# Running sums of stick-breaking attention taken out of PSUM in two parts, background matmuls budgeted by columns, softplus blocks folded two at a time

### What is the reference?

```python
for blk in range(L // SB_BLOCK):                      # 16 blocks of 128 queries
    logits = einsum('bqhd,bkhd->bhqk', q[:, q0:kend], k[:, :kend]) * scale
    mask = ki < qi
    log_fail = where(mask, log_sigmoid(-logits), 0.0)
    between = cumsum(log_fail, axis=3, reverse=True) - log_fail   # from the newest key back
    w = where(mask, exp(log_sigmoid(logits) + between), 0.0)
    outs.append(einsum('bhqk,bkhd->bqhd', w, v[:, :kend]))
```

### Which lines change?

A sum over more than 8 blocks (query groups 3 and 2) now leaves `ps[4]` twice: once when block c = 8 has been folded (rows 8 and up are complete then) and once at c = 0 (rows 0 to 7). Each part has its own `carry` buffer and its own DMAs; a sum of 8 blocks or fewer uses a third buffer. PE folds a block with c < 8 of such a sum only after the first copy (`part_out`). Folding starts when two blocks are ready, not four. The background of a phase-0 step is given by `room`: three times the block's width less 60 columns, less the columns of the folds and of the SSD pieces of the same step; before it was twice the width, whatever else the step did.

```diff
@@ -230,7 +230,8 @@
                 for idx in range(nblk):
                     c = nblk - 1 - idx
                     i = c - 4 * Q
-                    blocks.append(dict(hp=hp, Q=Q, u=u, idx=idx, c=c, i=i, q0=max(i, 0) * 128, slot=base + c, n=nblk))
+                    blocks.append(dict(hp=hp, Q=Q, u=u, idx=idx, c=c, i=i, q0=max(i, 0) * 128, slot=base + c, n_blocks=nblk,
+                                       part=int(nblk > 8 and c < 8), closes=c == 0 or (nblk > 8 and c == 8)))
                 base += nblk
             for ph in range(2):
                 tl = [dict(T, ph=ph) for T in blocks]
@@ -240,7 +241,6 @@
                     groups.append(tl[k_:k_ + st_])
     slot_prev, wt_prev = {}, {}
     for n, T in enumerate(tasks):
-        T["blocks"] = T["n"]
         T["n"] = n
     for n, T in enumerate(tasks):
         if T["ph"] == 0:
@@ -263,11 +263,21 @@
     def folds(seq, n, atleast):
 
         ready = [T for T in unfolded if T["n"] <= n - (3 if T["i"] >= 0 else 2)]
-        if len(ready) < atleast and not any(T["c"] == 0 for T in ready):
+        if len(ready) < atleast and not any(T["closes"] for T in ready):
             return
         for T in ready:
             unfolded.remove(T)
             seq.append(T)
+
+    def room(T, folding, m):
+
+        w = 512 - T["q0"]
+        cols = 3 * w - 60
+        if folding:
+            cols -= 240 + sum(min(280, 532 - X["q0"]) for X in folding)
+        for n, c, g in m:
+            cols -= {"scores": 280, "yoff": 530, "state": 530, "diag": 600, "tr": 1100}.get(n, 0) if not idle(n, c) else 0
+        return cols
 
     P.steps = []
     ex = []
@@ -294,7 +304,7 @@
                 S.need_qk[T["n"]] = []
                 need(S.need_qk[T["n"]], ("qk", T["hp"], T["Q"], 1))
                 need(S.need_qk[T["n"]], ("qk", T["hp"], T["c"] // 4, 1))
-                folds(S.folds, T["n"], 4)
+                folds(S.folds, T["n"], 2)
                 unfolded.append(T)
         while first and ph == 1 and late:
             S.mask_a.append(late.pop(0))
@@ -334,9 +344,9 @@
             T["age"] = 0
             late.append(T)
         if grp and ph == 0:
-            bg_step(S.bg_f, grp[0]["hp"], 2 * (512 - grp[0]["q0"]) + (512 if first else 0))
-            if queue:
-                run_micro(S.micro_f, queue.pop(0))
+            m = queue.pop(0) if queue else []
+            bg_step(S.bg_f, grp[0]["hp"], room(grp[0], S.folds, m) + (512 if first else 0))
+            run_micro(S.micro_f, m)
     P.tail_micro, P.tail_bg = [], []
     while queue:
         run_micro(P.tail_micro, queue.pop(0))
@@ -522,7 +532,7 @@
     nc.sbuf_base, nc.sbuf_top = mC
     ssdn = sb("ssdn", [128, D])
     spt = sb("spt", [128, NSLOT, 2, 512], BF16)
-    carry = [sb("carry%d" % u, [128, 256], BF16) for u in range(2)]
+    carry = [sb("carry%d" % i, [128, 256], BF16) for i in range(3)]
     wtb = [sb("wtb%d" % i, [128, 2, 512], BF16) for i in range(NWT)]
     ogst = [sb("ogst%d" % i, [128, 512], BF16) for i in range(2)]
     sz = [sb("sz%d" % i, [128, 1024], BF16) for i in range(2)]
@@ -584,7 +594,7 @@
     tap0, tapped, silued = sig("tap0"), sig("tapped"), sig("silued")
     dt_act, dt_dve = sig("dt_act"), sig("dt_dve")
     logits, weighed, masked, valued = sig("logits"), sig("weighed"), sig("masked"), sig("valued")
-    d_fold, d_carry = sig("d_fold"), [sig("d_carry%d" % u) for u in range(2)]
+    d_fold, d_carry, part_out = sig("d_fold"), [sig("d_carry%d" % i) for i in range(3)], sig("part_out")
     og_out = sig("og_out")
     d_og = [sig("d_og%d" % i) for i in range(2)]
     d_chunk = [[sig("d_%s%d" % (n, i)) for n in ("xsc", "bct", "btk", "sz")] for i in range(2)]
@@ -618,6 +628,10 @@
 
     def heads(ap):
         return ap.rearrange("p (h d) -> p h d", h=8)
+
+    def carry_of(T):
+
+        return 2 * T["part"] if T["n_blocks"] > 8 else 1
 
     def sp_ap(T):
         return spt[:, T["slot"], :, T["q0"]:512]
@@ -839,7 +853,7 @@
             if X["i"] >= 0:
                 pe.wait_ge(*masked.at(X["n"]))
             if T["idx"] > 0:
-                pe.wait_ge(*d_carry[T["u"]].at((T["hp"], T["Q"], 3)))
+                pe.wait_ge(*d_carry[carry_of(T)].at((T["hp"], T["Q"], 3)))
             for a_ in range(2):
                 ins = e.matmul(ps[b0 + a_][:, q0:512], lhsT=CB(CI_NEGGE), rhs=sap[:, a_, :], start=opens, stop=not opens,
                                skip_group_check=True)
@@ -852,6 +866,8 @@
             if T["idx"] == 0:
                 take(4, ("fold", hp, Q))
                 pe.wait_ge(*d_fold.at(0))
+            if T["part"]:
+                pe.wait_ge(*part_out.at((hp, Q)))
             pe.wait_ge(*weighed.at(T["n"]))
             if T["i"] >= 0:
                 pe.wait_ge(*masked.at(T["n"]))
@@ -863,9 +879,9 @@
                     x = 2 * a_ + half_
                     ins = e.matmul(ps[4][32 * x:32 * x + 32, lo - 256 * half_:256], lhsT=fold[:, c, :],
                                    rhs=spt[:, T["slot"], a_, lo:hi], start=T["i"] == (1 if half_ == 0 else 3),
-                                   stop=(c == 0), skip_group_check=True)
-            if c == 0:
-                ins.then_inc(*filled[4].up(("fold", hp, Q)))
+                                   stop=T["closes"], skip_group_check=True)
+            if T["closes"]:
+                ins.then_inc(*filled[4].up(("fold", hp, Q, c)))
 
         unit_at = {(u.kind, u.x, u.g, u.kd): u for u in P.units}
         for S in P.steps:
@@ -1410,12 +1426,16 @@
 
         def folded(seq):
             for T in seq:
-                if T["c"] == 0:
-                    hp, Q, u = T["hp"], T["Q"], T["u"]
-                    dve.wait_ge(*filled[4].at(("fold", hp, Q)))
+                if T["closes"]:
+                    hp, Q, k = T["hp"], T["Q"], carry_of(T)
+                    dve.wait_ge(*filled[4].at(("fold", hp, Q, T["c"])))
                     if (hp, Q) not in ((0, 3), (0, 0)):
-                        dve.wait_ge(*d_carry[u].at(carry_before(hp, Q) + (3,)))
-                    e.tensor_copy(out=carry[u][:], in_=ps[4][:, 0:256]).then_inc(*emptied[4].v.up(("fold", hp, Q)))
+                        dve.wait_ge(*d_carry[k].at(carry_before(hp, Q) + (3,)))
+                    ins = e.tensor_copy(out=carry[k][:], in_=ps[4][:, 0:256])
+                    if T["c"]:
+                        ins.then_inc(*part_out.up((hp, Q)))
+                    else:
+                        ins.then_inc(*emptied[4].v.up(("fold", hp, Q)))
 
         for S in P.steps:
             ssd(S.drain)
@@ -1743,13 +1763,17 @@
             ssd(S.drain)
             ssd(S.micro_a)
             for T in S.folds:
-                if T["c"] == 0:
-                    hp, Q, u, n = T["hp"], T["Q"], T["u"], T["blocks"]
-                    sp.wait_ge(*emptied[4].at(("fold", hp, Q)))
+                if T["closes"]:
+                    hp, Q, c, k = T["hp"], T["Q"], T["c"], carry_of(T)
+                    end = T["n_blocks"] - 1 if c or T["n_blocks"] <= 8 else 8
+                    if c:
+                        sp.wait_ge(*part_out.at((hp, Q)))
+                    else:
+                        sp.wait_ge(*emptied[4].at(("fold", hp, Q)))
                     for x in range(4):
                         a_, q_ = x // 2, 256 * (x % 2)
-                        e.dma_start(out=spt[127:128, T["slot"]:T["slot"] + n - 1, a_, q_:q_ + 256],
-                                    in_=carry[u][32 * x:32 * x + n - 1, :]).then_inc(*d_carry[u].up((hp, Q, x), 16))
+                        e.dma_start(out=spt[127:128, T["slot"]:T["slot"] + end - c, a_, q_:q_ + 256],
+                                    in_=carry[k][32 * x + c:32 * x + end, :]).then_inc(*d_carry[k].up((hp, Q, x), 16))
             for T in S.posts:
                 if T["c"] == 0:
                     hp, Q = T["hp"], T["Q"]
```

### Where does the old version spend its time?

How to read it: one execution, slowest core, us unless ns; L and a number is a source line. 1 busy time by engine, 2 the same in 40 slices (tenths; PEclk the granted TensorE clock), 3 DMA queues, 4 the chain that set the end, 5 groups by cost and what they waited for, 6 DMA issues and landing times.

```text
span 1340.2 us, 23675 instructions; the slowest of 8 cores (1331.5 to 1340.2 us)
## 1 busy us (share of the span) xinstructions
PE 1217.7 (91%) x7812; PEld 499.2 (37%) x7812; DVE 689.4 (51%) x1085; ACT 846.6 (63%) x1078; POOL 115.1 (9%) x201
## 2 busy tenths in 40 slices
PE   3899999989899799898999988998989889999997
PEld 1444445322334233234332334332324334444443
DVE  2459874565475375466466556556431232233366
ACT  3637763888788688788887877887875211112232
POOL 2300010000000001000000000000002111200022
PEclk9999999999999899999999999998989999999999
DMA  9746676323031223131311141123009833481643
GB/s 240 147 78 105 101 126 157 50 51 73 34 84 41 49 68 57 46 75 40 64 59 36 48 90 50 34 67 76 31 17 232 130 32 32 41 101 16 190 156 157
DMA packets 134821, 110.04 MB, mean 82 GB/s; under 512 B 85936, under 2 KB 115248, under 8 KB 134704
## 3 DMA queue, kind: packets, MB, share of 16 engines
q1 hardware_dynamic: 69920, 84.04, 20.8%
q0 software_dynamic: 64784, 24.48, 17.1%
HBM read 103.94 MB, written 28.44 MB: 99 GB/s over the span
## 4 chain that ended last, share of the span: by engine, by line
PE 68%; ACT 12%; issue 9%; DMA 5%; DVE 4%; SPq 2%; POOL 1%; ACTq 0%; DVEq 0%; POOLq 0%
PE ps L825 9%; PE ps L959 8%; PE ps L844 7%; PE ps L693 7%; ACT wtb L1126 6%; PE ps L643 6%; PE ps L951 4%; PE ps L974 4%; PE ps L944 4%; PE ps L657 3%; PE ps L689 3%; PE ps L924 3%; PE ps L893 3%; PE ps L864 2%; DMA spt<-carry 2%
## 5 line engine op out<-in xcount | busy, mean ns | idle before, releaser
L1126 ACT ACTIVATE wtb<-ps 128x1024 bf16<-128x1024 f32 (+2 forms) x320 | 272.3, 898 | 87.2 <-PE ps L825 53.4
L1126 ACT ACTIVATE spt<-ps 128x1024 bf16<-128x1024 f32 (+2 forms) x320 | 269.6, 896 | 46.0 <-PE ps L825 44.1
L825 PE MATMUL ps<-qT,kT 64*128 64x512 bf16 (+3 forms) x1280 | 218.2, 357 | 25.1 <-ACT wtb L1126 11.6
L844 PE MATMUL ps<-spt,cb 128*128 128x512 bf16 (+3 forms) x640 | 179.0, 363 | 34.2 <-DMA spt<-carry 23.8
L693 PE MATMUL ps<-hT,wst 128*128 128x512 bf16 x512 | 161.3, 396 | 0.0
L1153 ACT ACTIVATE gs<-ps,bgate 128x512 f32<-128x512 f32 x64 | 43.9, 687 | 183.7 <-PE ps L959 183.7
L825 PEld LDWEIGHTS ps<-qT,kT 64*128 64x128 bf16 x1280 | 62.8, 93 | 207.4 <-issue 201.3
L1476 DVE TENSOR_TENSOR tt<-ps,gs 128x512 f32<-128x512 f32 x64 | 44.2, 691 | 175.4 <-ACT gs L1153 175.4
L959 PE MATMUL ps<-hT,wst 128*128 128x512 bf16 x512 | 116.8, 382 | 0.0
L893 PE MATMUL ps<-wtb,vtok 128*64 128x512 bf16 (+3 forms) x640 | 90.6, 361 | 0.9 <-ACT wtb L1126 0.5
L844 PEld LDWEIGHTS ps<-spt,cb 128*128 128x128 bf16 x640 | 40.3, 99 | 136.1 <-issue 130.3
(11 more groups left out here) (146 smaller groups left out, 1470.0 us busy)
## 6 DMA issues: line engine op xcount, KB each, us to landing
seg<-cs_rows SPq DMA_DIRECT2D x32, 512.0 KB, 4.0
wst<-w_in POOLq DMA_DIRECT2D x32, 256.0 KB, 6.4
wst<-w_in POOLq DMA_DIRECT2D x5, 1024.0 KB, 13.7
region<-x SPq DMA_DIRECT2D x8, 512.0 KB, 13.4
xmore<-x SPq DMA_DIRECT2D x8, 512.0 KB, 14.1
sz_rows<-zst SPq DMA_DIRECT2D x32, 128.0 KB, 5.0
xs_rows<-xst SPq DMA_DIRECT2D x16, 256.0 KB, 3.2
xsc<-xs_rows SPq DMA_DIRECT2D x16, 256.0 KB, 3.0
```

The costliest lines, as they stand in the source:

```text
L825: ins = e.matmul(ps[b0 + a_][:, q0:512], lhsT=kT[par][pr, c * 128:(c + 1) * 128], rhs=qT[par][pr, Q * 512 + q0:(Q + 1) * 512], start=opens ...
L844: ins = e.matmul(ps[b0 + a_][:, q0:512], lhsT=CB(CI_NEGGE), rhs=sap[:, a_, :], start=opens, stop=not opens, skip_group_check=True)
L1126: e.activation(out=dst, in_=psall[:, b0:b0 + 2, q0:512], func=fn).then_inc(*weighed.up(n))
```

### How long did it take before?

| what | value |
|---|---|
| time, median of 3 runs | 1344.31 us (1343.99 to 1344.89) |
| profiled execution, its time | 1341.72 us |
| its span, slowest core | 1340.2 us (cores: 1331.5 to 1340.2) |
| granted TensorE clock, mean of a core | 0.975 to 0.982 of full |
| PE busy | 1217.7 us, 91% |
| ACT busy | 846.6 us, 63% |
| DVE busy | 689.4 us, 51% |
| DMA issued by SP's queue | 20.8% of 16 engines' span |

### What was predicted before the run?

The prediction took PE to be the bound in the attention, its largest single wait being for the running sums. Its terms summed as -20 + 6 + 6 - 2 = -10 us, giving 1334 us, range 1322 to 1347.

### Did it help?

Change in run time: -1.5%.

| what | before | after |
|---|---|---|
| profiled execution, its time | 1341.72 us | 1323.82 us |
| ratio after / before, 95% interval | | 0.9849 (0.9825 to 0.9873) |
| span, slowest core | 1340.2 us | 1322.3 us |
| granted TensorE clock, mean of a core | 0.975 to 0.982 | 0.988 to 0.997 |
| PE busy | 1217.7 us | 1194.2 us (129 of 7812 matmul records are missing, so a little low) |

A forecast was written before the change was run, and what follows sets the result against it.

The forecast's parts named there:

- The wait itself: PE's wait for the carry DMAs at a couple's first phase-1 step: 20 of 23.8 us expected back.
- The wait for the first copy: Query group 2, blocks 8 and 7 in one fold group: PE stands 0.8 us, 8 times, adding 6 us.
- The strongest way to the other side: DVE busy with SSD work at first copy: PE stands over 1.5 us in 16 long sums, 1352 us; slower 0.19.
- The extra fold groups: Folding by twos on PE: about four more groups in each of 16 couples, 64 x 0.1, adding 6 us.
- The column budget: Evening out steps with folds and SSD pieces takes 2 us off PE's waits for ACT (11.6 and 10.6 us).

### Why was the prediction right, and which terms were off?

The forecast was 10 us faster, by a sum of four terms; the kernel became about 20 us faster (ratio 0.9849, 0.9825 to 0.9873). The direction and the main mechanism, the wait for the carry DMAs, were right; the terms for the folds and for the column budget were too small, and one term was missing. That the time (1323.7 us) fell inside the stated range of 1322 to 1347 us, near its lower end, is partly luck: the clock and the budget gave over 20 us that the sum did not have, and the folds took back 8 us more than it had.

**Main cause.** Taking the sums out in two parts removes PE's wait for the carry DMAs at the start of phase 1, and with it the stretch at half clock that followed the wait, at eight of the nine places. With this part alone the kernel took 1316.5 us against 1341.5 us of before (0.9806); with the other two parts and the sums in one part it took 1339.0 us (0.998). On the slowest cores the parts alone took off 23.8 us of waits, added 7.5 us of a new one, and cut the time lost to the clock from 19.5 to 6.1 us: -29.7 us in all, against -25 measured, so these two causes more than cover the gain.

**The wait itself (20 of 23.8 us expected back): right, a little low.** All 23.8 us are gone, in the whole change and with the parts alone.

**Missing: the clock.** The sum had no term for it. Before, PE stood 0.8 to 6.2 us at each of nine carry waits, and behind each the granted clock was at half for about 3 to 6 us, while PE was busy. That lost about 16 us of full-speed time; with two stretches elsewhere the attention lost 19.5 us, and 3.3 us after the change. The page of before showed a mean of 0.975 to 0.982, which I put in the table and not in the sum. That the waits cause it was shown by filling them: with dead matmuls in the wait, and the DMA path as long as ever, the kernel took 1333.7 us, 8 us less, at a mean clock of 0.986 to 0.993. The Trainium skill, page "TensorE: Matmul & The Clock Gate", section "HAM oscillation — how this bites in real kernels", describes this: a wait for a DMA sends the clock back to half, and the next work starts slow. This case's trace agrees (0.51 behind a wait of 2.00 us). The waits of the page's example are longer than its 2 us of work between them; here one of 1.93 us was enough, and so were some of about 1 us.

**The wait for the first copy (6 us expected): right in kind.** It was 8.5 us, 8 times, where blocks 8 and 7 of query group 2 fall into one fold group: PE stood 0.75 to 1.5 us each time, against my 0.8. The strongest way to the other side, more than 1.5 us in each of 16 long sums, did not come: the eight sums of group 3 had no such stall. There block 8 closes a group by itself, and its copy had two blocks' time. Two of the stalls (1.13 us each, at 656 and 847 us) were followed by half clock as well, the other six were not.

**The extra fold groups (6 us expected): the count right, the waits behind them missing.** With folds starting at four blocks and the rest of the change kept, the kernel took 1307.5 us (0.9741), so folding by twos costs about 14 us. I took 64 more groups at 0.1 us. There are 64 more, and from its start to the start of what follows a group of four, eight and sixteen matmuls holds PE 0.23, 0.33 and 0.55 us, which makes the fixed part 0.12 us and the groups 8 us. The other 6 us are waits for which the sum had no term: 4.6 us more for `vtok` (v, which DVE copies out of the background projection) and 1.5 us more for the first copy. The Trainium skill, page "TensorEngine Tiling (Array Packing)", section "Key Properties", says that changing the tiling mode drains the engine. This case's trace agrees: the fold matmuls are the ones of 128*32 among wider ones, and elsewhere too two 512-column matmuls of 128*128 hold PE about 0.1 us longer (0.53 against 0.44 us, medians) when the tile shape changes behind them.

**The column budget (2 us expected, from shorter waits for ACT): too low, and not by that way.** From the parts alone (0.9806) to parts and budget with folds at four (0.9741) it is worth 0.65%, about 9 us. PE's waits for ACT hardly moved (33.3 and 33.1 us in all), and the clock has no clear share (2.6 to 6.1 us lost over the eight cores, then 3.1 to 4.8). What did move is how often PE changes its tile shape: with the budget the background matmuls come in 356 groups instead of 414, and the changes of shape in the attention fall from 1545 to 1479 (slowest core of each; two other cores show the same fall). At 0.1 us each I estimate 6.6 us from that; no run tests it alone.

Put together by the ratios: parts -26, budget -9, folds by twos +14 us, about -20 us. Taken one after the other in this order the ratios must come to the whole, so the sum is no test. The parts do not simply add: with the sums in one part the two others gave -0.2%, with the sums in two parts +0.4%.

### What carries over to other kernels?

Where TensorE is the bound, price an idle gap by the gap and by the granted clock of the stretch behind it: here 23.8 us of waits came with about 16 us lost at half clock. A result that is needed in pieces can leave the accumulator in pieces, so that only the last few rows hang on the last block. Each change of tile shape on TensorE cost about 0.1 us here, so gather matmuls of one shape into few long groups as long as nobody waits for them. And take a change of several parts apart: here the parts and the budget without folding by twos were some 14 us faster than the whole.

### What was not expected of the hardware?

Work that nobody needs made the kernel faster: 12 dead matmuls in each of 8 waits, 21.6 us of PE time, took 8 us off. And gaps as short as 1.13 us were followed by half clock in two places of the changed kernel, while a third of 1.13 us and one of 1.54 us were not, so the length of the gap alone does not decide it. The stretch of the first of these (clock is the third figure from the end):

```profile
653.00:656.00 3.00, 1.69 (x15) 0.47 (x13) 3.00 (x6) 2.27 (x3) 0.00 (x0) 1.00 0.00 0
656.00:659.00 3.00, 2.66 (x15) 0.83 (x20) 1.74 (x3) 1.02 (x1) 0.00 (x0) 0.65 0.02 4
```
